# Cached keys of a two-branch attention kernel: read turned from DRAM, or read as rows and turned on the chip

## The chip, the cores and the metric

The kernel runs on one core of a Trainium2 chip. The time is the device time of one execution, in microseconds (us), as the median of several runs. Everything is float32 in memory. The engines named below are TensorE (PE for its matmuls, PEld for its weight loads), VectorE (DVE), ScalarE (ACT) and SyncE (SP), which here only issues DMAs.

## What is computed

A two-layer encoder takes 1024 new frames (the prompt) and 8 running streams of 16 frames each (the samples), which also attend to 2048 cached frames. Cut to what matters here:

```python
def diff_attn_block(q, k, v, q_pos, k_pos, lam):      # branch A, 4 heads, two maps of 64 dims each
    s = jnp.einsum('bqhmd,bkhmd->mbhqk', q, k).astype(jnp.float32) * (HEAD_DIM ** -0.5)
    mask = (k_pos[None, :] // CHUNK) <= (q_pos[:, None] // CHUNK)
    p = jax.nn.softmax(jnp.where(mask, s, NEG_INF), axis=-1)
    w = p[0] - lam * p[1]
    return jnp.einsum('bhqk,bkhe->bqhe', w.astype(v.dtype), v)

def sb_attn_block(q, k, v, q_pos, k_pos):             # branch B, 8 heads of 64 dims
    z = jnp.einsum('bqhd,bkhd->bhqk', q, k).astype(jnp.float32) * (HEAD_DIM ** -0.5)
    mask = k_pos[None, :] < q_pos[:, None]
    log_fail = jnp.where(mask, jax.nn.log_sigmoid(-z), 0.0)
    after = lax.cumsum(log_fail, axis=3, reverse=True) - log_fail
    a = jnp.where(mask, jnp.exp(jax.nn.log_sigmoid(z) + after), 0.0)
    return jnp.einsum('bhqk,bkhd->bqhd', a.astype(v.dtype), v)

# samples: k_pos covers PAST_LEN + 16 frames, the keys are the cache and the 16 new ones
kd_all = jnp.concatenate([pk_da, kd], axis=1).reshape(b, n_past + t, DA_HEADS, 2, HEAD_DIM)
o_da = diff_attn_block(qd, kd_all, vd_all, q_pos, k_pos, lam)
```

A matmul sums over the 128 partitions. For the scores of a query against keys, the keys must therefore lie with their 64 or 128 dims across the partitions, and the cache stores each key frame as a row of 512 numbers (4 blocks of 128 dims).

## The kernel before, in words

Per layer there are three stages: a projection (`phase_project`), the attention (`phase_attention`) and a merge (`phase_merge`); a final norm ends the program. The projection and the merge are not touched.

The attention stage is a loop `h` of four passes, each over one block of 128 columns of the prompt's queries and keys. In a pass, one list of steps, written by `attention_steps` and the same for every engine, sets the order: each engine walks the list and issues only its own part, with semaphores between them. The list holds two kinds of work:

- the prompt: 16 items `n`, 8 of branch A and 8 of branch B, each one block of 128 queries against up to 1024 keys. An item is `scores` (PE, L753 and L755; 64 rows of the array per map), `functions` (ACT), `weights` (DVE; in branch B a running product along the keys, L964, and a product, L965, for each of two maps), `prob_t` (PE turns the weights in 128x128 blocks, L713; ACT or DVE copies each round of four blocks out of PSUM), `values` (PE, L774) and `out`.
- the samples: 4 items `i` a pass (two streams in branch A, two in branch B), each spread over four prompt items. The 2048 cached keys come in 4 pieces of 512, 1 MB each; `c_scores` multiplies a piece (PE, L738, four column tiles of 32), `c_functions` and `c_chunk` follow on ACT and DVE, and after the last piece `c_prob_t` and `c_values` (L800) run.

A round (`rounds`) is up to four transposes into one of two PSUM banks `tr`, taken in turn; round r waits until round r-2 is copied out. ACT copies the even rounds and DVE the odd ones. `merged` interleaves several lists of steps evenly. DVE and ACT each work strictly in the order of the list.

The cached keys come already turned: the host lays them out as dims by keys, so that `load_key_piece` (L612) brings 8 KB of contiguous bytes to each partition of `k_in`, and `c_scores` reads `k_in[ch]` at once. The 16 new keys of each stream are turned once at the start of the stage: SP loads all 128 new rows of both branches into `q_nat`, PE turns them (L698, 8 transposes beside the 8 of the queries), DVE keeps them in `kz` (L907), and before each sample item DVE copies the 16 keys of its stream into `ckn` (L933), behind the copy of its queries into `qzc`.

The two copies and the key operand of the scores in the code before:

```python
nc.vector.tensor_copy(qzc[:, :, :], src).then_inc(S["cqz_ready"], 1)
new = kz[i // 2][:, bass.ds(h * 2 - 2 + i % 2, 1), :, :].rearrange("p a c t -> p (a c) t")
nc.vector.tensor_copy(ckn[:, :, :], new).then_inc(S["cqz_ready"], 1)
...
keys = ckn if ch == NEW else k_in[ch]
```

## Time and profile before

| | |
|---|---|
| median of 3 runs | 3387.55 us (3381.83 to 3389.7) |
| the profiled execution | 3387.55 us, span 3384.8 us |
| mean granted clock of TensorE | 0.888 |
| PE busy | 2959.9 us, 87% of the span, 17504 matmuls |
| PEld busy | 2178.7 us, 64% |
| DVE busy | 1394.5 us, 41% |
| ACT busy | 869.3 us, 26% |
| DMA | 516.29 MB, mean 153 GB/s; 239025 packets |

The span is one execution from its first instruction to its last. "Busy" is the time in which at least one instruction of the engine was under way. The granted clock is the share of TensorE's full speed: 1.0 is 2.4 GHz and 0.5 is 1.2 GHz, and a value between is a mean over both. In the timeline a row stands for several instructions of one kind in a row: its time reaches to the end of the last, which overlaps the start of the next row, so that what a group costs is read from its start to the next row's start.

### The profile page before, as it was taken

How to read it: one execution, taken by the hardware profiler on the slowest of the kernel's cores; microseconds unless marked ns; L12 is line 12 of the kernel's file. 1: busy time of each engine (PE TensorE's matmuls, PEld its weight loads, DVE VectorE, ACT ScalarE, POOL GpSimd, SP SyncE). 2: the span in 40 equal slices, each digit the busy share in tenths (PEclk: the TensorE clock that was granted, in tenths of full speed). 3: DMA queues.
4: the chain of work that ended last, by engine and by line, in shares of the span. 5: the costliest groups of instructions: out<-in, count | busy, mean ns of one | idle time of the engine just before them, and what ended most of it. 6: DMA issues, size and time to landing. Idle time of an engine off the chain costs nothing. (4 is left out here: it accounts for less than half of the span.)

```text
span 3384.8 us, 46707 instructions
## 1 busy us (share of the span) xinstructions
PE 2959.9 (87%) x17504; PEld 2178.7 (64%) x17504; DVE 1394.5 (41%) x2163; ACT 869.3 (26%) x1479; POOL 0.2 (0%) x4
## 2 busy tenths in 40 slices
PE   5999999888887878779889999997878888786895
PEld 4888888556454545568668888884554545455684
DVE  4521210155464546464364221002545546455543
ACT  3100211142342424220030011112424334342101
POOL 0000000000000000000000000000000000000000
PEclk9999999787877889789989999997878887877898
DMA  5322221464646655253242222216655564644444
GB/s 181 140 88 83 99 99 47 167 225 169 215 170 207 219 200 213 93 196 129 92 160 103 100 96 74 99 47 219 225 174 202 203 201 165 213 182 159 149 138 161
DMA packets 239025, 516.29 MB, mean 153 GB/s; under 512 B 18593, under 2 KB 89377, under 8 KB 216225
## 3 DMA queue, kind: packets, MB, share of 16 engines
q1 hardware_dynamic: 238832, 513.72, 43.1%
q8 instruction: 122, 2.00, 0.2%
q14 instruction: 71, 0.57, 0.0%
HBM read 433.43 MB, written 84.93 MB: 153 GB/s over the span
## 5 line engine op out<-in xcount | busy, mean ns | idle before, releaser
L185 PE MATMUL A_acc<-A_w_hi,A_ht_hi 128*128 128x512 f32 x1728 | 675.4, 391 | 5.9 <-DVE A_w_lo L326 5.9
L185 PE MATMUL A_acc<-A_w_hi,A_ht_lo 128*128 128x512 f32 x1728 | 673.9, 390 | 0.0
L185 PE MATMUL A_acc<-A_w_lo,A_ht_hi 128*128 128x512 f32 x1728 | 673.7, 390 | 0.0
L753 PE MATMUL B_sc<-B_kt,B_qt 64*128 64x512 f32 (+3 forms) x768 | 388.0, 619 | 14.0 <-DVE B_kt L917 7.7
L185 PEld LDWEIGHTS A_acc<-A_w_hi,A_ht_hi 128*128 128x128 f32 x1728 | 325.5, 188 | 73.8 <-issue 6.6
L185 PEld LDWEIGHTS A_acc<-A_w_hi,A_ht_lo 128*128 128x128 f32 x1728 | 325.3, 188 | 67.7
L185 PEld LDWEIGHTS A_acc<-A_w_lo,A_ht_hi 128*128 128x128 f32 x1728 | 325.5, 188 | 67.1
L753 PEld LDWEIGHTS B_sc<-B_kt,B_qt 64*128 64x128 f32 x768 | 148.6, 223 | 224.9 <-issue 188.5
L774 PE MATMUL B_ov<-B_nat_v,B_wt 128*128 128x64 f32 (+1 forms) x1728 | 257.3, 309 | 17.0 <-ACT B_wt L845 17.0
L774 PEld LDWEIGHTS B_ov<-B_nat_v,B_wt 128*128 128x128 f32 x1728 | 243.1, 223 | 24.8 <-issue 24.8
L231 ACT ACTIVATE A_w_hi<-A_w_raw 128x2048 fp32r<-128x2048 f32 x48 | 89.4, 1908 | 467.4 <-PE A_acc L185 463.9
L713 PE MATMUL B_tr<-ident,B_ew 128*128 128x128 f32 x864 | 166.1, 323 | 26.2 <-DVE B_wt L917 15.9
L326 DVE TENSOR_TENSOR A_w_lo<-A_w_raw,A_w_hi 128x2048 fp32r<-128x2048 f32 x48 | 107.9, 2289 | 195.0 <-ACT A_w_hi L231 194.9
L738 PE MATMUL B_csc<-B_k,B_qzc 128*32 128x512 f32 x1024 | 168.7, 737 | 13.8 <-DVE B_co_st L1016 12.7
L964 DVE TENSOR_TENSOR_SCAN B_surv<-B_fun 128x255 f32<-128x255 f32 (+7 forms) x128 | 172.3, 1346 | 0.0
L373 DVE COPY A_stage<-A_acc 128x512 f32<-128x512 f32 x72 | 49.7, 691 | 295.6 <-PE A_acc L185 265.9
L938 DVE TENSOR_REDUCE B_stats<-B_sc 128x1 f32<-128x256 f32 (+7 forms) x128 | 96.9, 757 | 138.6 <-PE B_sc L755 138.6
L713 PEld LDWEIGHTS B_tr<-ident,B_ew 128*128 128x128 f32 x864 | 115.8, 165 | 53.8 <-issue 49.4
L845 ACT ACTIVATE B_wt<-B_tr 128x512 f32<-128x512 f32 (+3 forms) x160 | 84.0, 525 | 251.1 <-PE B_tr L713 250.8
L755 PEld LDWEIGHTS B_sc<-B_masks_r 128*128 128x128 f32 x256 | 55.7, 218 | 143.8 <-issue 137.9
L861 ACT ACTIVATE B_ew<-B_sc,B_stats 128x256 f32<-128x256 f32 (+7 forms) x128 | 94.8, 740 | 170.1 <-DVE B_stats L938 170.0
L800 PE MATMUL B_csc<-B_v,B_pt 128*32 128x128 f32 x4096 | 135.0, 284 | 2.5 <-issue 2.5
(134 smaller groups left out, 3247.8 us busy)
## 6 DMA issues: line engine op xcount, KB each, us to landing
B_k<-in_cache_da_k SPq DMA_DIRECT2D x64, 1024.0 KB, 4.8
B_v<-in_cache_da_v SPq DMA_DIRECT2D x64, 1024.0 KB, 9.3
B_k<-in_cache_sb_k SPq DMA_DIRECT2D x64, 1024.0 KB, 5.0
B_v<-in_cache_sb_v SPq DMA_DIRECT2D x64, 1024.0 KB, 8.9
A_w_raw<-in_w_in SPq DMA_DIRECT2D x48, 1024.0 KB, 5.5
tmp_gates<-A_stage SPq DMA_DIRECT2D x72, 256.0 KB, 2.0
D_gate<-tmp_gates SPq DMA_DIRECT2D x72, 256.0 KB, 3.6
D_w_raw<-in_w_merge SPq DMA_DIRECT2D x32, 512.0 KB, 5.7
```

What stands on the lines that cost most here:

```text
L185: last = nc.tensor.matmul(acc[:, i % RING, :], h[:, k, t * P:(t + 1) * P], w[:, b, k, :], start=(n == 0), stop=(n == 3 * KC - 1))
L231: nc.scalar.activation(w_hi[:, blk_buf(blk), half * HALF:(half + 1) * HALF, :], w_raw[:, half, :].rearrange("p (k c) -> p k c", k=HALF), A ...
L326: nc.vector.tensor_tensor(w_lo[:, b, half * HALF:(half + 1) * HALF, :], w_raw[:, half, :].rearrange("p (k c) -> p k c", k=HALF), w_hi[:, b ...
L713: last = nc.tensor.transpose(tr[:, r % 2, j * P:(j + 1) * P], block_, ident[:, :])
L738: last = nc.tensor.matmul(csc[32 * c:32 * c + 32, 0:w], qzc[:, c, :], keys[:, c, :], start=True, stop=not masked)
L753: nc.tensor.matmul(sc[:, m, c:e], qkt[0][m * HD:(m + 1) * HD, qb * P:(qb + 1) * P], qkt[1][m * HD:(m + 1) * HD, c:e], start=True, stop=(e ...
L774: last = nc.tensor.matmul(ov[:, cols], wt[:, u, j * P:(j + 1) * P], nat_v[a][:, j, cols], start=(j == 0), stop=(j == qb))
L800: last = nc.tensor.matmul(csc[32 * c:32 * c + 32, 0:P], pt[:, j, 32 * c:32 * c + 32], v_in[s][:, j % PIECE, c * P:(c + 1) * P], start=(j = ...
L845: nc.scalar.activation(dst, src, ACT.Copy, scale=1.0 if scale is None else scale).then_inc(S["f_a"], 1)
L861: nc.scalar.activation(e, z, ACT.Exp, scale=-1.0, bias=stats[n % 2][:, m:m + 1], accum_out=stats[n % 2][:, 2 + m:3 + m]).then_inc(S["s_fre ...
L938: nc.vector.tensor_reduce(out=stats[n % 2][:, m:m + 1], in_=sc[:, m, 0:(n + 1) * P], axis=AX.X, op=ALU.min)\
L964: step_(nc.vector.tensor_tensor_scan(out_, in_, in_, 1.0, ALU.mult, ALU.bypass))
```

## The change

The host no longer turns the cached keys; they arrive as rows, like the values. `load_key_piece` now brings 4 rows of 2 KB to each partition. On the chip, each piece is turned by four rounds of four 128x128 transposes (`key_t`), one round for each block of 128 dims, and copied by ACT and DVE in turn into one of two new buffers `ckt`, which `c_scores` reads. The 16 new keys of a stream are loaded for each item into `k_new`, turned by one more round of four small transposes (`new_key_t`) and copied straight into `ckn`. The loads and transposes of new keys at the start of the stage, `kz` and its copies go away. The rounds for the piece of an item n are merged with the item's first group of steps (weights of n, scores and functions of n+1, values of n-1). A key buffer is now free for the next load when its last round is turned, no longer when the scores are done.

```diff
@@ attention_steps @@
         s = NPIECE - 1 - q
+        keys = [(rounds, "key_t", i, s, c) for c in range(NC)]
+        if q == 0:
+
+            keys.insert(1, (rounds, "new_key_t", i))
...
-        merged(work)
+        merged(keys, work)
@@ phase_attention, buffers @@
-        k_in = [sbuf(f"B_k{s}", [P, NC, BLK]) for s in range(4)]
+        k_in = [sbuf(f"B_k{s}", [P, PIECE, BLK]) for s in range(4)]
+        ckt = [sbuf(f"B_ckt{p}", [P, NC, BLK]) for p in range(2)]
-        kz = [sbuf(f"B_kz{a}", [P, B, NC, DEC_SEQ]) for a in range(2)]
+        k_new = sbuf("B_kn", [DEC_SEQ, BLK])
@@ SP @@
-                    new = dram["k_da" if a == 0 else "k_sb"]
-                    sp.dma_start(q_nat[:, 1, a * BLK:(a + 1) * BLK], new[l, SEQ:SEQ + P, :]).then_inc(S["q_in"], 16)
...
-                        if kind == "c_scores" and step[2] != NEW:
-                            _, i, s = step
+                        if kind == "key_t" and step[3] == NC - 1:
+
+                            _, i, s, _, r = step
                             if not (last and i == CITEMS - 1):
-
-                                sp.wait_ge(S["c_qk"], h * NCH + (chunk_of(i, s) + 1))
+                                turned(sp, h, r)
                                 load_key_piece(*of(h, i + 1), s)
+                                if s == NPIECE - 1:
+
+                                    turned(sp, h, new_key[i])
+                                    load_new(*of(h, i + 1), k_new, "k", S["kn_in"])
@@ PE @@
+                        elif kind == "key_t":
+                            _, i, s, c, r = step
+                            if (s, c) == (NPIECE - 1, 0):
+
+                                bank_free(r + 1)
+                                pe.wait_ge(S["kn_in"], (h * CITEMS + i + 1) * 16)
+                            bank_free(r)
+                            if c == 0:
+                                pe.wait_ge(k_sems[s], (h * CITEMS + i + 1) * 16)
+                            transpose_round(r, [k_in[s][:, j, c * P:(c + 1) * P] for j in range(PIECE)])
+                        elif kind == "new_key_t":
+                            for j in range(NC):
+                                last = nc.tensor.transpose(tr[:, r % 2, j * DEC_SEQ:(j + 1) * DEC_SEQ], k_new[:, j * P:(j + 1) * P],
+                                                           ident[0:DEC_SEQ, 0:DEC_SEQ])
+                            last.then_inc(S["turned"], 1)
...
-                                pe.wait_ge(k_sems[ch], (h * CITEMS + i + 1) * 16)
+                                copied(pe, h, last_key[i, ch])
...
-                            keys = ckn if ch == NEW else k_in[ch]
+                            keys = ckn if ch == NEW else ckt[(4 * i + NPIECE - 1 - ch) % 2]
@@ copies on ACT and DVE @@
+                elif kind == "key_t":
+                    _, i, s, c, r = step
+
+                    t = 4 * i + NPIECE - 1 - s - 2
+                    used = chunk_of(t // 4, NPIECE - 1 - t % 4) + 1
+                    eng.wait_ge(S["c_qk"], h * NCH + used)
+                    turned(eng, h, r)
+                    copy(ckt[t % 2][:, c, :], tr[:, r % 2, :])
@@ DVE @@
-                    nc.vector.tensor_copy(kz[a][:, :, :, :], tr[:, a, :].rearrange("p (c b t) -> p b c t", c=NC, b=B)).then_inc(S["kz_ready"], 1)
...
-                            nc.vector.tensor_copy(ckn[:, :, :], new).then_inc(S["cqz_ready"], 1)
@@ host @@
-        "cache_da_k": turned(cache_da_k),
+        "cache_da_k": c(cache_da_k).reshape(DEPTH, DEC_BATCH, PAST_LEN, WIDTH),
```

How the order moves, on the two engines that the argument speaks of. First PE in branch B, at the group of steps of prompt item 14: the scores of item 15 (`B_sc`, against `B_kt`) and the values of item 13 (`B_ov`). Before:

```order
L750 REGISTER_ALU
L753 MATMUL B_sc<-B_kt,B_qt 128x512 x2
L755 MATMUL B_sc<-B_masks_r 128x128
L750 REGISTER_ALU
L753 MATMUL B_sc<-B_kt,B_qt 128x512 x2
L755 MATMUL B_sc<-B_masks_r 128x128
L768 REGISTER_ALU
L774 MATMUL B_ov<-B_nat_v,B_wt 128x64 x12
```

and now, where `B_tr<-ident,B_k` are the transposes of a cached piece:

```order
L718 MATMUL B_tr<-ident,B_k 128x128 x4
L771 REGISTER_ALU
L774 MATMUL B_sc<-B_kt,B_qt 128x512 x2
L776 MATMUL B_sc<-B_masks_r 128x128
L718 MATMUL B_tr<-ident,B_k 128x128 x4
L771 REGISTER_ALU
L774 MATMUL B_sc<-B_kt,B_qt 128x512 x2
L776 MATMUL B_sc<-B_masks_r 128x128
L588 REGISTER_ALU
L718 MATMUL B_tr<-ident,B_k 128x128 x8
L789 REGISTER_ALU
L795 MATMUL B_ov<-B_nat_v,B_wt 128x64 x12
```

One round of the piece now stands ahead of each of the two scores and two rounds stand between the scores and the values.

Then DVE in branch B, at the weights of item 14 (`B_surv` is the running product, `B_ew` the weights, once for each map). Before:

```order
L961 REGISTER_ALU
L964 SCALAR_TENSOR_TENSOR B_surv<-B_fun 128x895
L76 REGISTER_ALU
L965 TENSOR_TENSOR B_ew<-B_surv,B_ew 128x896
L961 REGISTER_ALU
L964 SCALAR_TENSOR_TENSOR B_surv<-B_fun 128x895
L76 REGISTER_ALU
L965 TENSOR_TENSOR B_ew<-B_surv,B_ew 128x896
L988 REGISTER_ALU
L989 COPY B_csurv<-B_csurv 128x1
```

and now, where `B_ckt` is the buffer of turned keys:

```order
L990 REGISTER_ALU
L993 SCALAR_TENSOR_TENSOR B_surv<-B_fun 128x895
L76 REGISTER_ALU
L994 TENSOR_TENSOR B_ew<-B_surv,B_ew 128x896
L990 REGISTER_ALU
L993 SCALAR_TENSOR_TENSOR B_surv<-B_fun 128x895
L76 REGISTER_ALU
L994 TENSOR_TENSOR B_ew<-B_surv,B_ew 128x896
L584 REGISTER_ALU
L948 COPY B_ckt<-B_tr 128x512
L1017 REGISTER_ALU
```

DVE's first copy of a key round stands behind both maps of the weights, and ahead of the running product over the sample's previous piece.

## Rows read from the trace of the kernel before

**Rows 1.** The page, busy us (share of the span) xinstructions of each engine.

```profile
PE 2959.9 (87%) x17504; PEld 2178.7 (64%) x17504; DVE 1394.5 (41%) x2163; ACT 869.3 (26%) x1479; POOL 0.2 (0%) x4
```

**Rows 2.** Busy time by stage; columns: window, length, engines with instruction counts, PEclk, DMA share, GB/s.

```profile
640.00:1440.00 800.00, 658.71 (x5080) 411.51 (x5080) 415.17 (x707) 290.83 (x540) 0.00 (x0) 0.80 0.56 197
...
2320.00:3105.00 785.00, 659.38 (x5080) 408.26 (x5080) 409.77 (x695) 289.35 (x537) 0.00 (x0) 0.80 0.56 195
```

**Rows 3.** The same view, the four passes of the head loop in layer 0.

```profile
664.00:854.00 190.00, 164.14 (x1238) 102.62 (x1238) 98.08 (x164) 68.20 (x127) 0.00 (x0) 0.79 0.62 215
...
1048.00:1240.00 192.00, 159.67 (x1280) 100.38 (x1280) 101.85 (x173) 72.87 (x136) 0.00 (x0) 0.84 0.60 208
...
sum 766.00, PE 647.03 PEld 403.49 DVE 401.89 ACT 284.70 POOL 0.00; mean PE 161.76 PEld 100.87 DVE 100.47 ACT 71.18 POOL 0.00
```

**Rows 4.** Waits of PE in that loop: total us, times, longest.

```profile
PE B_tr L713 <- issue: 23.5, 6, 6.2
PE B_tr L713 <- DVE B_pt L917: 15.0, 19, 3.1
```

**Rows 5.** Timeline of PE: start us, us, line, operation, count, idle before.

```profile
887.16 1.55 PE L753 MATMUL B_sc<-B_kt,B_qt 64*128 64x512 f32 x4
...
965.52 2.93 PE L753 MATMUL B_sc<-B_kt,B_qt 64*128 64x512 f32 x4
...
1004.93 0.60 PE L713 MATMUL B_tr<-ident,B_probs 128*128 128x128 f32 x4
...
1010.18 1.06 PE L738 MATMUL B_csc<-B_k,B_qzc 128*32 128x512 f32 x8
...
1015.45 0.66 PE L713 MATMUL B_tr<-ident,B_ew 128*128 128x128 f32 x4
1016.04 1.08 PE L800 MATMUL B_csc<-B_v,B_pt 128*32 128x128 f32 x32
...
1030.27 3.81 PE L713 MATMUL B_tr<-ident,B_probs 128*128 128x128 f32 x16
1033.88 4.14 PE L774 MATMUL B_ov<-B_nat_v,B_wt 128*128 128x64 f32 x32
```

**Rows 6.** Busy time by stretches of the clock, second pass of the loop.

```profile
849.50:877.80 28.30, 19.43 (x65) 9.62 (x65) 7.63 (x22) 7.36 (x19) 0.00 (x0) 0.58 0.62 202
877.80:942.70 64.90, 58.11 (x448) 33.91 (x446) 39.12 (x73) 32.72 (x64) 0.00 (x0) 1.00 0.69 237
...
949.50:963.20 13.70, 11.96 (x182) 8.14 (x180) 8.09 (x14) 4.88 (x8) 0.00 (x0) 1.00 0.49 169
963.20:997.30 34.10, 31.93 (x107) 18.65 (x111) 17.02 (x27) 11.29 (x18) 0.00 (x0) 0.50 0.42 156
```

**Rows 7.** The same stretches, the work on tile B_tr alone.

```profile
942.70:949.50 6.80, 3.62 (x17) 2.84 (x16) 1.28 (x3) 1.15 (x2) 0.50 0.20 77
...
963.20:997.30 34.10, 5.63 (x22) 4.30 (x22) 1.43 (x4) 2.39 (x4) 0.50 0.42 156
```

**Rows 8.** By tile, B_tr: min/median/max ns of one.

```profile
L917 DVE COPY B_pt<-B_tr x96: 269/691/693, 708.3 to 3088.9; 128x512 f32<-128x512 f32 x80, 16x128 f32<-16x128 f32 x16
L845 ACT ACTIVATE B_pt<-B_tr x64: 248/597/659, 708.7 to 3087.9; 128x512 f32<-128x512 f32 x48, 16x128 f32<-16x128 f32 x16
```

**Rows 9.** By tile, B_surv.

```profile
L964 DVE TENSOR_TENSOR_SCAN B_surv<-B_fun x128: 403/1342/2284, 727.1 to 3068.8; 128x127 f32<-128x127 f32 x16, 128x255 f32<-128x255 f32 x16, 128x383 f32<-128x383 f32 x16, 128x511 f32<-128x511 f32 x16
L965 DVE TENSOR_TENSOR B_ew<-B_surv,B_ew x128: 291/758/1226, 727.5 to 3071.1; 128x128 f32<-128x128 f32 x16, 128x256 f32<-128x256 f32 x16, 128x384 f32<-128x384 f32 x16, 128x512 f32<-128x512 f32 x16
```

**Rows 10.** DMA issues: KB each, median us to landing.

```profile
B_k<-in_cache_da_k SPq DMA_DIRECT2D x64, 1024.0 KB, 4.8
B_v<-in_cache_da_v SPq DMA_DIRECT2D x64, 1024.0 KB, 9.3
```

**Rows 11.** Timeline of PE, the start of the attention stage.

```profile
648.81 1.97 PE L698 MATMUL B_tr<-ident,B_fun 128*128 128x128 f32 x8 [12.59 <-DMA B_fun<-out_k_sb]
...
655.12 1.11 PE L713 MATMUL B_tr<-ident,B_nat_q 128*128 128x128 f32 x4 [1.05 <-DVE B_kz L907]
```

More of the change, by code:

```diff
@@ L551, in phase_attention @@
         F = (S["f_a"], S["f_v"])
+        new_key = {s[1]: s[-1] for s in STEPS if s[0] == "new_key_t"}
+        last_key = {s[1:3]: s[-1] for s in STEPS if s[0] == "key_t"}
         last_slice = {s[1]: s[-1] for s in STEPS if s[0] == "slice_t"}
@@ L569, in phase_attention @@
                     + [(S[f"ost{k}"], 16 * ITEMS // 4) for k in range(4)] + [(S[k], 16 * NC * 2) for k in ("cost0", "cost1")]
-                    + [(S[k], 16 * CITEMS) for k in ("vn_in",)] + [(s, 16 * CITEMS) for s in k_sems + v_sems])
+                    + [(S[k], 16 * CITEMS) for k in ("kn_in", "vn_in")] + [(s, 16 * CITEMS) for s in k_sems + v_sems])
         def chunk_of(i, ch):
@@ L615, in load_value_piece, with load_new @@
                     sp.dma_start(v_in[s][:, :, :], piece(dram["cache_da_v" if i < 2 else "cache_sb_v"][l], h, i, s)).then_inc(v_sems[s], 16)
-                def load_new_values(h, i):
+                def load_new(h, i, dst, kind, sem):
                     row = bass.ds((h * 2 - 2 + i % 2) * DEC_SEQ + SEQ, DEC_SEQ)
-                    sp.dma_start(v_new[:, :], dram["v_da" if i < 2 else "v_sb"][l, row, :]).then_inc(S["vn_in"], 16)
+                    sp.dma_start(dst[:, :], dram[kind + ("_da" if i < 2 else "_sb")][l, row, :]).then_inc(sem, 16)
                 def load_slice(h, dst, src, sem):
@@ L690, in _ @@
             def _(pe):
-                pe.wait_ge(S["q_in"], 64)
-                for kind in range(2):
-                    for a in range(2):
-                        if kind == 1:
-                            pe.wait_ge(S["qz_ready"], a + 1)
-                        for c in range(NC):
-                            last = nc.tensor.transpose(tr[:, a, c * P:(c + 1) * P],
-                                                       q_nat[:, kind, a * BLK + c * P:a * BLK + (c + 1) * P], ident[:, :])
-                        last.then_inc(S["q_tr"], 1)
-                pe.wait_ge(S["kz_ready"], 2)
+                pe.wait_ge(S["q_in"], 32)
+                for a in range(2):
+                    for c in range(NC):
+                        last = nc.tensor.transpose(tr[:, a, c * P:(c + 1) * P], q_nat[:, 0, a * BLK + c * P:a * BLK + (c + 1) * P], ident[:, :])
+                    last.then_inc(S["q_tr"], 1)
+                pe.wait_ge(S["qz_ready"], 2)
                 pe.wait_ge(S["masks_ready"], 1)
@@ L823, in copy_round @@
                     copy(qkt[which][:, half * BLK:(half + 1) * BLK], tr[:, r % 2, :], -SCALE if which == 0 else None)
+                elif kind == "key_t":
[5 more added lines that the diff above has]
+                    copy(ckt[t % 2][:, c, :], tr[:, r % 2, :])
+                elif kind == "new_key_t":
+                    i = step[1]
+                    eng.wait_ge(S["c_qk"], h * NCH + (chunk_of(i - 1, NEW) + 1))
+                    turned(eng, h, r)
+                    copy(ckn[:, :, :], tr[:, r % 2, 0:NC * DEC_SEQ].rearrange("p (c k) -> p c k", c=NC))
                 elif kind == "prob_t":
@@ L904, in _ @@
                         ins.then_inc(S["zero_set"] if u == 0 else S["qz_ready"], 1)
-                for a in range(2):
-                    dve.wait_ge(S["q_tr"], a + 3)
-                    nc.vector.tensor_copy(kz[a][:, :, :, :], tr[:, a, :].rearrange("p (c b t) -> p b c t", c=NC, b=B)).then_inc(S["kz_ready"], 1)
                 dve.wait_ge(S["zero_set"], 5)
                 dve.wait_ge(S["qz_ready"], 2)
-                dve.wait_ge(S["kz_ready"], 2)
                 with dve.Fori(1, NC + 1) as h:
@@ L1427 @@
     rows = lambda a, n: c(np.broadcast_to(np.asarray(a)[:, None], (DEPTH, P) + np.asarray(a).shape[1:])) if n else a
-    def turned(keys):
-        k = np.asarray(keys).reshape(DEPTH, DEC_BATCH * NPIECE, BLK, NC, P)
-        return c(k.transpose(0, 1, 4, 3, 2))
     w = np.asarray(w_in).reshape(DEPTH, 2, KC // 2, P, NBLK, BLK)
@@ L1447 @@
     dram = {k: nc.dram_tensor("in_" + k, v.shape, F32, kind="ExternalInput").ap() for k, v in arrays.items()}
-    for k in ("cache_da_v", "cache_sb_v"):
+    for k in ("cache_da_k", "cache_da_v", "cache_sb_k", "cache_sb_v"):
         dram[k] = dram[k].rearrange("l b (s j p) c -> l (b s) p j c", p=P, j=PIECE)
```

17 lines of the change are left out of this document (9 added, 8 removed).

## Prediction

> **What bounds the kernel now.** I read the page's totals first: the reader is to see that PE, at 87% of the span, is the only engine near its limit, while DVE and ACT stand at 41% and 26% [rows 1]. Then the windows by stage. The change touches the attention alone, once a layer; there PE is busy 658.7 of 800 us in one layer and 659.4 of 785 in the other, at a granted clock of 0.80, with DVE near 415 us, ACT near 290 and the DMA engines at 0.56 [rows 2]. The two layers are alike, so one of them is read closely and counted twice. Its four passes take 191.5 us each (766 / 4), of which PE is busy 161.8 and idle 29.7, at a clock of 0.79 to 0.84 [rows 3]; I take 0.81. The longest idle time of PE lies ahead of the slices that open a pass, 23.5 us in 6 places, where no new work is put; the waits on a copy of a transposed block come to a few us a pass [rows 4]. So nearly every added us of PE work is a us of time, and the question is at which clock it runs.
>
> **What a transpose costs.** At the full clock a round of four transposes, between other work, takes 0.59 us from its start to the next row's (1015.45 to 1016.04). At the half clock 16 of them in one run take 3.61 us (1030.27 to 1033.88), so 0.90 a round. Where rounds follow each other without other work they go at the pace of banks and copies: eight rounds from 1004.93 to 1010.18, 0.66 each [rows 5]. That other work suffers more from the clock is seen in the scores: the same four matmuls take 1.55 us at 887.16 and 2.93 at 965.52 [rows 5], where the clock is 1.00 and 0.50 [rows 6], a ratio of 1.9. For the mix with transposes (0.90 / 0.59 = 1.5) I take 1.8.
>
> **The change part by part.**
> - Added on PE: 64 pieces a layer (16 a pass), each four rounds, so 64 rounds of four transposes a pass, 2048 transposes in all: 64 x 0.59 = 37.8 us a pass in time of the full clock. The four rounds of new keys a pass add about 1 us (estimated at under half a full round, their matmuls having 16 columns). Together 38.8.
> - The clock. With a half-clock share c of the busy time, a busy us holds (1 - c) + c / 1.8 us of full-clock work. Now c = 2 x (1 - 0.81) = 0.38, so a pass holds 161.8 x 0.831 = 134.5 us of such work; with the new rounds 173.3. Where c stays 0.38, the pass is busy 208.5 us. But the half-clock stretches are not idle ones: from 963.2 to 997.3 PE is busy 31.9 of 34.1 us at 0.50, on scores that use 64 of 128 rows and values of 64 columns, with only 22 transposes among 107 matmuls [rows 6, 7]. And from 942.7 to 949.5 all 17 matmuls are transposes [rows 7], after which the clock is 1.00 [rows 6]. The new rounds put four full-array blocks of work into just these places: the start of a pass (28.3 us at 0.58) and the large items of branch B. I expect the two long slow stretches to lose about half, the short ones around the sample's last rounds to stay, and take c = 0.25: 173.3 / 0.889 = 195.0 us busy a pass, 33.2 more than now.
> - Copies: 32 more a pass on DVE at 0.69 us and 32 on ACT at 0.60 [rows 8], 22 and 19 us. DVE then has some 123 of about 227 us, ACT 90. They are hidden under PE's work, with one exception: in branch B the first key copy on DVE stands behind both maps of the weights. For the largest item these are 2 x (2.28 + 1.23) = 7.0 us [rows 9]. PE reaches the third key round after two scores (2 us each by 1.55 for a smaller one) and two rounds (1.2), some 5.2 us, and waits for that bank, about 1.8 us. Four or five items of a pass are near that size; less what other DVE waits shrink, +3 us a pass. Bounds: -6 (PE's present waits for copies covered by new work) and +16 (each of the 64 rounds waits 0.25 us more).
> - The scores of a piece now wait for the copies of its last round. Prompt transposes stand between the two, so this costs nothing; were they absent it would be one copy, 0.69 us, 64 times a layer, which lies within the +16.
> - Loads: the pieces keep their bytes but come as 2 KB rows, as the values do. Those land in 9.3 us where the keys' 8 KB runs land in 4.8 [rows 10]. A buffer is refilled once it has been turned, three prompt items before the next use, some 40 us, at a DMA share of 0.56; nothing. The small load of new keys sits in the same SP queue just behind the piece's own wait, already met; nothing.
> - Removed: DVE's copy into `ckn` ahead of each sample item, whose place the copy of the queries keeps; nothing. At the start of the stage two loads, 8 transposes and two copies go: from 648.81 to 655.12 there are 6.3 us [rows 11], of which about 2.5 fall away, 5 us for both layers.
>
> The sum: 8 passes x (33.2 + 3) = 290, less 5: +285 us. The profiled execution took 3387.55 us, which is also the median, so the forecast is 3672 us.
>
> A rule of the skill speaks against the clock's part of this. The page shows a stretch of nothing but transposes, after which the clock is full [rows 6, 7]. The Trainium skill (TensorE: Matmul & The Clock Gate, section "Part 4: PE-mode transpose") says that transposes do not count as activity for the clock in the way that matmuls do; by it the rounds would thin out what counts, and the sum would be that of the third rival below. The trace speaks against it in this one stretch.
>
> **The rivals.**
> 1. The clock stays as it is, c = 0.38: 46.7 + 3 a pass, +398 - 5 = +393, 3780 us. For it: slow stretches last although PE is busy, so it may be the kind of the surrounding work that holds them.
> 2. Banks and copies set the pace: each key round waits for a copy that stands behind other work on DVE. With c = 0.25 and +16 a pass: 8 x 49.2 - 5 = +389, 3776 us. For it: two rounds stand side by side in each item. Against it: on ACT the copies are quick, and every other round is ACT's.
> 3. The clock falls, c = 0.5: 173.3 / 0.778 = 222.8, +61 + 3 a pass, +507, 3895 us.
> 4. The other side, no slower than before: the new rounds lift the clock through the whole loop and fill PE's waits. At c = 0 a pass is busy 173.3 us; it decides where idle time then falls from 29.7 to under 18.2. The 23.5 us at the opening of passes (6 a pass) have no key round ahead of them and stay, and the waits for the sample's results are serial, so I see no more than 6 us to be filled: with c = 0.1, 173.3 / 0.956 = 181.3, +19.5 - 6, +103 in all, 3491 us, is the least I can argue for.
>
> **Chances and range.** The forecast's case, c from 0.15 (173.3 / 0.933, 3598 us) to 0.33 (173.3 / 0.853, 3737 us): 0.62. Rivals 1 and 2 together: 0.24. Rival 3: 0.04. A fuller clock than c = 0.15, but slower than before: 0.08. Rival 4: 0.02, half of it within 0.2%, which is about what a measurement of this kernel can tell from no change. So faster 0.01, same 0.01, slower 0.98. For 8 in 10 I go from 3560 to 3800 us.
>
> **What would show it.** The count of PE's matmuls rises by 2048 + 128 - 16 to 19664. The four passes of the loop take about 227 us each, PE busy 195 of them, at a granted clock near 0.87; the first rival shows 0.81, the third 0.75. The transposes of `B_k` stand at 0.59 us a round at the full clock. Waits of PE's transposes for DVE's copy into `ckt` come to 2 to 5 us a pass in branch B; at 15 or more the second rival holds. SP's loads of key pieces make nobody wait. The forecast is wrong in its main step if the passes gain less than 20 us or more than 55.

## The result and the profile after

The changed kernel takes 3616.93 us (median of 4 runs, 3588.51 to 3622.75) against 3388.62 us for the kernel before (4 runs): a ratio of 1.0667, 95% interval 1.0625 to 1.0709. That is +228 us, where +285 was forecast (3672, range 3560 to 3800).

The page of the changed kernel: engine totals, the granted clock of TensorE in 40 slices of the span, two rows of the costliest groups, and the two kinds of piece loads.

```profile
PE 3153.7 (87%) x19664; PEld 2367.0 (66%) x19664; DVE 1565.5 (43%) x2399; ACT 1003.8 (28%) x1751; POOL 0.2 (0%) x4
...
PEclk9999999888988889979989999999889899898898
...
L718 PE MATMUL B_tr<-ident,B_k 128*128 128x128 f32 x2048 | 335.8, 301 | 43.4 <-DVE B_ckt L948 27.3
...
B_k<-in_cache_da_k SPq DMA_DIRECT2D x64, 1024.0 KB, 5.3
B_v<-in_cache_da_v SPq DMA_DIRECT2D x64, 1024.0 KB, 9.6
```

Against [rows 1] the 2160 added matmuls of the forecast are there (17504 to 19664). PE's busy time grew by 194 us, DVE's by 171 and ACT's by 135, and the span by 223 (3384.8 to 3607.5). The page of the kernel before shows this line for the clock:

```profile
PEclk9999999787877889789989999997878887877898
```

The sevens of its two attention stages have become eights and nines. The group of the new transposes alone is busy for 335.8 us, more than PE gained in all. Part of the difference is that the time of a group overlaps its neighbours' in such rows, and part is that the old work became cheaper: the group of the prompt's scores is busy for 388.0 us on the page before and 343.2 on this one, with the same 768 matmuls. So the rows of the new instructions don't tell the price of the change; the windows over the whole loop do.

The windows view of the changed kernel, the four passes of layer 0 (columns as in [rows 2]; they answer to [rows 3]):

```profile
651.50:872.00 220.50, 185.95 (x1538) 123.33 (x1538) 123.06 (x202) 88.83 (x168) 0.00 (x0) 0.89 0.61 207
872.00:1093.00 221.00, 193.52 (x1492) 130.10 (x1496) 122.49 (x200) 88.84 (x168) 0.00 (x0) 0.86 0.49 163
...
sum 883.00, PE 751.82 PEld 500.46 DVE 491.99 ACT 355.23 POOL 0.00; mean PE 187.96 PEld 125.12 DVE 123.00 ACT 88.81 POOL 0.00
```

The same view, the whole loop as one window, of the kernel before:

```profile
655.10:1425.20 770.10, 654.51 (x5064) 408.51 (x5064) 404.89 (x688) 287.78 (x536) 0.00 (x0) 0.81 0.56 195
```

and of the changed kernel:

```profile
651.50:1534.50 883.00, 751.82 (x6152) 500.46 (x6152) 491.99 (x807) 355.23 (x672) 0.00 (x0) 0.89 0.51 173
```

By these two rows a pass takes 220.75 us instead of 192.5 (a quarter of each): +28.2, of which +24.3 are busy time of PE and +3.9 idle time, while the clock went from 0.81 to 0.89. Eight times 28.2, less the 3.6 us by which the loop begins earlier in each layer, is 219 us, next to 223 in the span.

The waits of PE in the loop of layer 0, changed kernel (total us, times, longest):

```profile
PE B_tr L718 <- DVE B_ckt L948: 44.0, 40, 4.6
...
PE B_csc L759 <- DVE B_qzc L962: 9.8, 12, 0.9
PE B_tr L718 <- ACT B_ckt L880: 9.5, 11, 1.1
...
PE B_tr L718 <- DVE B_pt L948: 5.5, 17, 0.4
```

and rows of the same view of the kernel before that stand beside those of [rows 4]:

```profile
PE B_csc L738 <- DVE B_ckn L933: 13.9, 16, 0.9
...
PE B_ov L774 <- ACT B_wt L845: 8.5, 4, 2.1
PE B_tr L713 <- DVE B_wt L917: 8.0, 4, 2.0
...
PE B_csc L811 <- DVE B_osc L1010: 6.1, 4, 1.5
```

Waits for the copies of keys came (44.0 + 9.5 us, 13.4 a pass); waits for `B_pt` fell from 15.0 to 5.5, the 13.9 for `ckn` gave way to 9.8 for `qzc`, and of the last three rows shown of before the first and the third have no successor, while the second, `B_wt` by DVE, fell from 8.0 to 1.6. The row of 6.1 us for `B_osc` looks like the least of them. The experiments show that it is not.

### The profile page after: what moved, and what is told of

Read it like the earlier page. It is cut to its first block and busy times, and to the rows that moved or that the text cites. A ratio compares the mean times of both kernels' runs of the same rounds, so it can differ in the third digit from the quotient of the medians.

```text
span 3607.5 us, 52841 instructions
## 1 busy us (share of the span) xinstructions
PE 3153.7 (87%) x19664; PEld 2367.0 (66%) x19664; DVE 1565.5 (43%) x2399; ACT 1003.8 (28%) x1751; POOL 0.2 (0%) x4
## 5 line engine op out<-in xcount | busy, mean ns | idle before, releaser
L718 PE MATMUL B_tr<-ident,B_k 128*128 128x128 f32 x2048 | 335.8, 301 | 43.4 <-DVE B_ckt L948 27.3
L774 PE MATMUL B_sc<-B_kt,B_qt 64*128 64x512 f32 (+3 forms) x768 | 343.2, 556 | 7.7 <-DVE B_kt L948 7.7
L718 PEld LDWEIGHTS B_tr<-ident,B_k 128*128 128x128 f32 x2048 | 240.7, 152 | 162.4 <-issue 59.5
L948 DVE COPY B_ckt<-B_tr 128x512 f32<-128x512 f32 x272 | 186.8, 687 | 138.7 <-PE B_tr L718 138.1
L795 PE MATMUL B_ov<-B_nat_v,B_wt 128*128 128x64 f32 (+1 forms) x1728 | 231.1, 290 | 0.0
L795 PEld LDWEIGHTS B_ov<-B_nat_v,B_wt 128*128 128x128 f32 x1728 | 224.6, 209 | 0.0
L774 PEld LDWEIGHTS B_sc<-B_kt,B_qt 64*128 64x128 f32 x768 | 133.0, 201 | 125.4 <-issue 123.6
L759 PE MATMUL B_csc<-B_ckt,B_qzc 128*32 128x512 f32 x1024 | 157.8, 691 | 20.6 <-DVE B_co_st L1045 12.7
L718 PEld LDWEIGHTS B_tr<-ident,B_ew 128*128 128x128 f32 x864 | 98.6, 148 | 116.3 <-issue 59.3
L880 ACT ACTIVATE B_ckt<-B_tr 128x512 f32<-128x512 f32 x240 | 143.6, 598 | 71.4 <-PE B_tr L718 70.8
```

Source lines behind the costliest of these rows:

```text
L718: last = nc.tensor.transpose(tr[:, r % 2, j * P:(j + 1) * P], block_, ident[:, :])
L759: last = nc.tensor.matmul(csc[32 * c:32 * c + 32, 0:w], qzc[:, c, :], keys[:, c, :], start=True, stop=not masked)
L774: nc.tensor.matmul(sc[:, m, c:e], qkt[0][m * HD:(m + 1) * HD, qb * P:(qb + 1) * P], qkt[1][m * HD:(m + 1) * HD, c:e], start=True, stop=(e ...
L795: last = nc.tensor.matmul(ov[:, cols], wt[:, u, j * P:(j + 1) * P], nat_v[a][:, j, cols], start=(j == 0), stop=(j == qb))
L880: nc.scalar.activation(dst, src, ACT.Copy, scale=1.0 if scale is None else scale).then_inc(S["f_a"], 1)
L948: nc.vector.tensor_copy(dst, src).then_inc(S["f_v"], 1)
```

## The experiments

Times are medians in us. Each ratio is to the kernel before, run in the same session. Where an experiment says that keys come turned, the host lays them out as in the kernel before, the scores read them from `k_in`, and the rounds on the chip are extra work whose result is not read; the refill of a key buffer then waits for its scores again. These runs keep the change's part for new keys, and with it a swap of engines that is worth 86 to 111 us by itself when no other round is added (the last three runs). So they are compared with each other and with the changed kernel; their distance from the kernel before holds the swap as well.

### The transposes without their copies

All rounds of transposes as in the changed kernel, with keys that come turned; each copy of a round moves one column:

```diff
-                    copy(ckt[t % 2][:, c, :], tr[:, r % 2, :])
+                    copy(ckt[t % 2][:, c, 0:1], tr[:, r % 2, 0:1])
...
-                            keys = ckn if ch == NEW else ckt[(4 * i + NPIECE - 1 - ch) % 2]
+                            keys = ckn if ch == NEW else k_in[ch]
```

> All key rounds of the change run on TensorE, but the keys still come turned from DRAM and the scores read them from there, so each copy of a round is cut from 512 columns to 1. My theory: the cost of the change is the transposes on TensorE, partly paid back by a higher granted clock (0.89 against 0.81 in the passes), and the waits for 512-column copies add about 4 us a pass. Then this kernel is about 35 us below the changed one, near 3580 us, at a clock of 0.89 in the passes. Rival, that the copies set the pace: it falls by 100 us or more, to 3520 us or less.

Measured 3551.77, ratio 1.048 (1.0454 to 1.0505). The windows view, whole loop of layer 0:

```profile
651.30:1516.80 865.50, 758.88 (x6152) 513.74 (x6152) 420.86 (x807) 306.10 (x672) 0.00 (x0) 0.87 0.50 176
```

That is 65 us below the changed kernel, between the 35 of the theory and the 100 of the rival. The transposes with everything that they bring carry 161 of the 228 us, and the full copies the other 65. The clock is high without full copies too, so it isn't they that lift it.

### A quarter of the width

As above, but each transpose turns only 32 of the 128 dims: it still streams 128 columns through 128 rows, into 32 columns of the array.

```diff
-                            transpose_round(r, [k_in[s][:, j, c * P:(c + 1) * P] for j in range(PIECE)])
+                            for j in range(PIECE):
+                                last = nc.tensor.transpose(tr[0:32, r % 2, j * P:(j + 1) * P], k_in[s][:, j, c * P:c * P + 32], ident[:, :])
...
```

> As the run with cut copies, but each transpose takes only 32 of the 128 dims, so it loads 32 columns of weights and uses a quarter of the array while it streams the same 128 columns. My theory is that full-array work lifts the clock: here the clock stays at 0.80 to 0.82 in the passes, and the kernel is as slow as or slower than the one with full transposes although it does less, 3600 to 3660 us. Rival, that any busy TensorE lifts the clock: 0.88 or more, and 3560 us or less.

Measured 3511.45, ratio 1.036 (1.0333 to 1.0387). The windows view, same loop:

```profile
650.90:1505.30 854.40, 746.33 (x6152) 480.96 (x6152) 419.30 (x808) 303.48 (x672) 0.00 (x0) 0.88 0.51 178
```

The clock stays at 0.88. My reason for its rise was that the new rounds are full-array work; by that, a quarter of the width should have given most of the rise back. It gave back none, and the time even fell by 40 us, with PE's weight loads at 481 us instead of 514. The reason falls, and the numbers are those of the rival; the next runs show that not just any busy TensorE lifts the clock.

### One transpose a round, and three short ones

With keys that come turned and one-column copies, once a single full transpose in each round, in place of four:

```diff
+                            transpose_round(r, [k_in[s][:, 0, c * P:(c + 1) * P]])
```

> One full transpose in each key round instead of four, copies of one column, keys turned in DRAM: what the rounds cost beyond the transposes themselves. If the cost is proportional to transposes, a quarter of 161 us is 40 us: 3430 us. If each round has a fixed price (semaphores, the switch between kinds of work) it is more: 3450 to 3490 us. Clock in the passes 0.82 to 0.84.

and once four again, but three of them on 32 of the 128 keys (32 rows, 32 streamed columns):

```diff
+                            last = nc.tensor.transpose(tr[:, r % 2, 0:P], k_in[s][:, 0, c * P:(c + 1) * P], ident[:, :])
+                            for j in range(1, PIECE):
+                                last = nc.tensor.transpose(tr[:, r % 2, j * P:j * P + 32], k_in[s][0:32, j, c * P:(c + 1) * P], ident[0:32, 0:32])
...
```

> As the run with one-column copies, but three of the four transposes of each round take only 32 of the 128 keys, so they load 128 columns of weights into 32 rows of the array and stream 32 columns instead of 128; the first of each round stays full. The run with 32 dims in place of 128 kept the raised clock, so my first theory (full-array work lifts it) fell. New theory: what lifts the clock is how many columns stream through how many rows, and the width does not matter; here that falls to about a third of it, so the clock in the passes is near that of the run with one transpose a round, 0.82 to 0.85. Rival, any busy TensorE lifts the clock: 0.88 or more as in the run with four full transposes.

Measured 3555.28, ratio 1.0516 (1.0474 to 1.0557), for one transpose, and 3877.19, ratio 1.1466 (1.1412 to 1.152), for the short ones. Both expectations missed: one transpose a round came 65 us above the dearer case and just below the clock that I had put, and three short ones beside it pull the clock to 0.70, where one case had 0.82 to 0.85 and the other 0.88. The windows view of the loop with one transpose a round:

```profile
650.50:1505.40 854.90, 728.25 (x5384) 455.91 (x5384) 419.49 (x807) 305.45 (x672) 0.00 (x0) 0.81 0.51 178
```

with one full and three short ones:

```profile
650.60:1665.60 1015.00, 930.96 (x6152) 604.79 (x6152) 422.64 (x808) 307.08 (x672) 0.00 (x0) 0.70 0.43 150
```

and the page's row of the short ones:

```profile
L741 PE MATMUL B_tr<-ident,B_k 32*128 32x32 f32 x1536 | 228.0, 262 | 0.0
```

Three of four transposes, 1536 of them, cost nothing that can be measured: with them (3551.77) and without them (3555.28) the intervals overlap. The clock is why: 0.87 with all four, 0.81 with one. Made short, the same 1536 instructions cost 322 us, 94 more than the 228.0 for which they are themselves busy, since the clock falls to 0.70 and the old work slows (a matmul of the prompt's values takes 383 ns in the mean instead of 323). Here a transpose that does a sixteenth of the work is far dearer than a full one. Rows and streamed columns were made fewer together, so their effects aren't told apart.

### The copies

One transpose a round, with the full copy of 512 columns:

```diff
-                            transpose_round(r, [k_in[s][:, j, c * P:(c + 1) * P] for j in range(PIECE)])
+                            transpose_round(r, [k_in[s][:, 0, c * P:(c + 1) * P]])
```

> As the run with one transpose a round, but with copies of 512 columns in full. Four transposes with full copies came 65 us above four with one-column copies. Theory: the copies' price is DVE's place in the order of branch B and does not depend on the transposes: 50 to 80 us above the run with one transpose and one-column copies. Rival, the copies cost only together with the transposes' own time: 30 us or less above it.

Measured 3660.31, ratio 1.0819 (1.077 to 1.0868). The windows view:

```profile
651.40:1562.10 910.70, 769.15 (x5384) 481.12 (x5384) 490.46 (x807) 353.13 (x672) 0.00 (x0) 0.76 0.48 167
```

Beside the run with one-column copies (3555.28) the full copies cost 105 us here, more than the 50 to 80 that I allowed and more than the 65 among four transposes. The two rows show both parts: PE's idle time went from 126.7 to 141.6 us in this layer (length less busy), its busy time from 728 to 769, at a clock of 0.76 instead of 0.81. Most of the price of the waits is paid in the clock. This run has only a quarter of the changed kernel's new transposes, and is slower than it (1.0819 against 1.0667, intervals apart).

Then the changed kernel with all copies of key pieces on ACT, the other rounds as before:

```diff
-    COPIER = [r % 2 for r in range(ROUNDS)]
+    key_rounds = {s[-1] for s in STEPS if s[0] == "key_t"}
+    COPIER = [0 if r in key_rounds else r % 2 for r in range(ROUNDS)]
```

> The changed kernel with all copies of key rounds on ACT and none on DVE. In its profile TensorE waits 44 us a layer on DVE's copies into the turned buffer, and 9.5 us on ACT's. My theory: the waits come from DVE's copies standing behind the weights of branch B; on ACT half of them go, so 20 to 60 us less than the changed kernel, 3560 to 3600 us. Rival: ACT's own order waits for the same weights, the waits only change their name, 3610 to 3625 us.

Measured 3540.66, ratio 1.0442 (1.039 to 1.0493): 76 us faster than the changed kernel, more than the 20 to 60 of the theory. The waits of PE:

```profile
PE B_tr L719 <- ACT B_ckt L881: 20.1, 45, 1.1
...
PE B_tr L719 <- ACT B_wt L881: 18.4, 16, 2.3
```

The 53.5 us of waits for key copies in the loop are 20.1 here, and ACT's copies of weights come later in exchange. The time is that of one-column copies (1.0442 and 1.048, overlapping), so what the copies cost in the changed kernel is their place in DVE's order. Which place is read from the timelines, and it is mostly not the one that the forecast named. That one, in a large item of branch B of the changed kernel; first DVE's timeline (start, us):

```profile
1044.65 1.09 DVE L994 TENSOR_TENSOR B_ew<-B_surv,B_ew 128x896 f32<-128x896 f32 x1
1045.66 0.68 DVE L948 COPY B_ckt<-B_tr 128x512 f32<-128x512 f32 x1
```

and PE's:

```profile
1045.39 0.62 PE L718 MATMUL B_tr<-ident,B_k 128*128 128x128 f32 x4
1046.40 0.66 PE L718 MATMUL B_tr<-ident,B_k 128*128 128x128 f32 x4 [0.39 <-DVE B_ckt L948]
```

The copy ends at 1046.34, behind the second map's product, and PE's fourth key round goes at 1046.40, after 0.39 us. The longest wait stands elsewhere, in a small item of branch B, 4.56 us once in each pass. DVE's timeline and then PE's:

```profile
981.47 2.30 DVE L1029 TENSOR_REDUCE B_cstats<-B_probs 128x1 f32<-128x2064 f32 x1
983.68 0.68 DVE L948 COPY B_ckt<-B_tr 128x512 f32<-128x512 f32 x1
```

```profile
984.51 0.66 PE L718 MATMUL B_tr<-ident,B_ew 128*128 128x128 f32 x2 [4.56 <-DVE B_ckt L948]
```

DVE's second key copy of the item stands behind the running product of the sample's piece and a minimum over 2064 scores of a sample of branch A (2.30 us), and PE waits for the bank with the next turn of the prompt's weights, not with a key round.

### The order of the rounds

The changed kernel with all key rounds of an item ahead of its other work:

```diff
-        merged(keys, work)
+        merged(keys)
+        merged(work)
```

> The changed kernel with the four key rounds of an item ahead of its other steps and not merged with them, so DVE copies its two before the weights. My theory: the 44 us a layer of waits on DVE's key copies fall under 20, but the rounds run at the pace of banks (0.66 us and not 0.59) and the weights start about 1.5 us later, so 3590 to 3625 us. Rival: delayed weights cost more than the waits did, 3640 us or more.

Measured 3783.21, ratio 1.118 (1.1112 to 1.1248). My theory was 158 us or more below that, and the rival came true. The waits of PE, from 660 to 1548 us, most of the loop:

```profile
PE B_tr L719 <- ACT B_wt L881: 45.0, 18, 6.1
```

The rounds delay the scores, by those ACT's functions and DVE's weights, and PE waits up to 6.1 us for the copies of turned weights, a row that had 3.9 us in the kernel before and 6.2 in the changed one. The clock in the loop is 0.83, where the changed kernel has 0.89. Spreading the rounds, as the change does, is worth some 170 us.

### Loads of 2 KB rows

The kernel before, with only the layout in DRAM changed: keys come as rows and are not turned, so the samples' scores are taken against wrong numbers.

```diff
-        "cache_da_k": turned(cache_da_k),
+        "cache_da_k": c(cache_da_k).reshape(DEPTH, DEC_BATCH, PAST_LEN, WIDTH),
...
```

> The kernel before with only the layout of the loads changed: the cached keys come as rows of 2 KB and are not turned, so the samples' scores are taken against wrong keys. My theory and my prediction: the loads are hidden, so no change, 3380 to 3395 us, with landings of 5 to 9 us. Rival, a slower transfer shows: over 3400 us and waits of TensorE for B_k.

Measured 3387.43 against 3395.98, ratio 0.9989 (0.9957 to 1.0021): no change, as the forecast said of the loads.

### Transposes at the opening of a pass

The kernel before with four rounds of transposes of `ident` ahead of each pass, copied by one column:

```diff
+    for k in range(4):
+        rounds("warm_t")
     merged(slice_in(0))
```

> The kernel before, with 16 transposes of the identity (four rounds, one column copied of each, result unused) at the opening of each pass. My theory: in the half-clock stretch at a pass's start (28 us at 0.58) they bring the rise forward; they cost 3.7 us a pass and give back 8 to 10, so 3340 to 3360 us and a clock of 0.84 in the passes. Rival, transposes do not count for the clock: the clock stays at 0.81 and the time rises by 8 x 3.7 = 30 us to 3418 us.

Measured 3386.34, ratio 0.9987 (0.9957 to 1.0017): no change, neither the gain of the theory nor the 30 us more of the rival. Where the 16 transposes a pass were won back wasn't looked into. The timeline of PE and then the windows view at the start of the second pass:

```profile
850.59 3.46 PE L717 MATMUL B_tr<-ident 128*128 128x128 f32 x15 [6.95 <-issue]
```

```profile
850.00:856.00 6.00, 3.65 (x16) 3.24 (x16) 0.16 (x1) 0.34 (x2) 0.00 (x0) 0.50 0.61 225
856.00:884.00 28.00, 25.91 (x86) 11.90 (x86) 10.39 (x28) 9.92 (x25) 0.00 (x0) 0.57 0.44 136
```

The added transposes run behind the idle time of the opening (6.95 us) and not in it. The 28 us behind them have a clock of 0.57; the 28.3 us of [rows 6], which begin in the idle time, have 0.58. So one burst of dense work ahead of this stretch of light work (scores on 64 rows, values of 64 columns) doesn't lift its clock. In the changed kernel key rounds stand inside the same stretch, and in the second pass it isn't lifted either, by the windows view:

```profile
870.00:898.00 28.00, 24.36 (x91) 15.39 (x91) 8.42 (x21) 9.28 (x23) 0.00 (x0) 0.50 0.53 171
```

55 of these 91 matmuls are transposes. In the other three passes the 28 us from the first slice on have 0.67 to 0.76, where the kernel before has 0.56 to 0.64.

### New keys alone, and a swap of the two copiers

The part of the change for new keys, with pieces that come turned; one transpose of `ident` stands ahead of the four small ones in each round:

```diff
-        keys = [(rounds, "key_t", i, s, c) for c in range(NC)]
-        if q == 0:
-            keys.insert(1, (rounds, "new_key_t", i))
+        keys = [(rounds, "new_key_t", i)] if q == 0 else []
...
+                            nc.tensor.transpose(tr[:, r % 2, 0:P], ident[:, :], ident[:, :])
```

> Only the new keys' part of the change, with one transpose of the identity ahead of each of the 32 small rounds: loaded, turned and copied for each sample item; the cached keys come turned as before. Theory: 5 us saved at the start of the two stages, 32 rounds at 0.3 to 0.5 us added: 3385 to 3405 us, no change that can be told. Rival, the small load or its round stalls TensorE by 1 us or more each: 3420 us or more.

Measured 3301.59, ratio 0.9769 (0.9728 to 0.9811): 86 us faster than before, where the forecast had next to nothing for this part (about 1 us more a pass, 5 less at the start), and this run's own theory 3385 to 3405. One more round for each sample item shifts the count of rounds: the rounds behind the queries of the first and the third sample item change their copier, ACT for DVE and back, and the next item's shift undoes it. By the list of steps these are 17 of the 64 rounds of a pass. That can be done with no other edit, in the kernel before:

```diff
-    COPIER = [r % 2 for r in range(ROUNDS)]
+    COPIER, shift = [], 0
+    for s in STEPS:
+        if s[0] == "c_queries":
+            shift += 1
+        elif s[0].endswith("_t"):
...
+            COPIER.append((s[-1] + shift) % 2)
```

> The kernel before with nothing but another share of the copies: the engine that copies a round (ACT or DVE) is swapped after each sample item's queries, as one more round per sample item swaps it; no work is added or removed. The new keys' part alone came out at 3302 us against 3388 before, where I had put it at no change. Theory: not the new keys but this swap did it, because ahead of the samples' output DVE no longer has a 0.69 us copy in front of `osc`, a 1.5 us wait of TensorE goes, and the clock does not fall to its half level for 34 us behind it: 3295 to 3325 us, clock 0.85 or more in the passes. Rival: the removed copy of the new keys on DVE and the start of the stage did it: 3380 to 3395 us here.

Measured 3267.64 (6 runs, 3255.09 to 3286.62) against 3378.41, ratio 0.969 (0.9649 to 0.973): 111 us faster than before, below the 3295 to 3325 of the theory, and the fastest of all versions. The windows view, whole loop of layer 0:

```profile
654.40:1358.70 704.30, 595.19 (x5064) 371.41 (x5064) 401.29 (x683) 288.43 (x540) 0.00 (x0) 0.89 0.61 213
```

PE has the same 5064 matmuls and is busy 59.3 us less, at 0.89 instead of 0.81. Where the clock came from is read at the samples' output. The kernel before, DVE's timeline:

```profile
961.26 0.69 DVE L917 COPY B_wt<-B_tr 128x512 f32<-128x512 f32 x1 [4.01 <-PE B_tr L713]
...
962.35 0.35 DVE L1010 TENSOR_SCALAR B_osc<-B_csc,B_cstats 128x128 f32<-128x128 f32 x1
```

and PE's, same place:

```profile
962.75 0.43 PE L811 MATMUL B_csc<-B_osc,pair_sum 128*64 128x128 f32 x2 [1.52 <-DVE B_osc L1010]
```

DVE copies a round of the prompt's weights (0.69 us) before it forms `osc`, PE waits 1.52 us, and 0.4 us after this matmul starts, the clock is 0.50 for 34.1 us [rows 6]. The loop of layer 0 has four such waits, one a pass, and each is followed within 2.4 us by such a stretch; the windows view of the kernel before shows the other three:

```profile
768.60:799.30 30.70, 28.98 (x99) 17.92 (x101) 14.92 (x24) 11.09 (x18) 0.00 (x0) 0.50 0.39 141
...
1161.10:1178.20 17.10, 15.73 (x58) 9.35 (x55) 8.71 (x14) 6.14 (x12) 0.00 (x0) 0.50 0.56 212
1345.50:1379.50 34.00, 32.03 (x107) 18.65 (x111) 16.95 (x27) 11.29 (x18) 0.00 (x0) 0.50 0.32 120
```

The runs with rows from DRAM and with transposes at the opening have the same four waits, and behind each 17 to 34 us at 0.50. With the fourth of [rows 6] PE is busy 108.7 us in the stretches of the kernel before. At the full clock, by the scores' ratio of 1.9 [rows 5], I estimate 57.2: 51.5 us a layer. With the swap, the same place in the timeline of PE:

```profile
937.83 0.66 PE L719 MATMUL B_tr<-ident,B_ew 128*128 128x128 f32 x4
938.42 0.43 PE L817 MATMUL B_csc<-B_osc,pair_sum 128*64 128x128 f32 x2
```

and in the windows view behind it:

```profile
947.80:951.20 3.40, 2.98 (x13) 1.13 (x13) 1.78 (x3) 0.96 (x2) 0.00 (x0) 0.50 0.99 368
951.20:975.00 23.80, 22.20 (x136) 14.10 (x133) 19.96 (x26) 13.83 (x21) 0.00 (x0) 1.00 0.27 96
```

No wait, and 3.4 us at the half clock instead of 34.1. The clock still falls, 9.4 us behind this matmul and with no such wait ahead of it, but it comes back at once; the other three passes have a stretch of 3.4 us each too. In the run with new keys alone, which has the same copiers and no such wait, these stretches last 3 to 10 us. So the wait is not needed for a fall of the clock; what goes with it, in these traces, is that the fall lasts. The four short stretches take about 6 us a layer off the estimate, and the waits themselves (6.1 us) come back to it: some 52 us a layer, 103 in both. That the swap gains 111 us is measured. That it gains them through this wait is read from the traces and fits in size, but no run took this wait away alone, and 17 copies a pass change their engine.

### Pieces turned on the chip, new keys as before

The other part of the change: the key rounds of the pieces stay, the new keys are turned at the start of the stage again (`kz`, `ckn`). Its core:

```diff
-        if q == 0:
-            keys.insert(1, (rounds, "new_key_t", i))
...
+                            new = kz[i // 2][:, bass.ds(h * 2 - 2 + i % 2, 1), :, :].rearrange("p a c t -> p (a c) t")
+                            nc.vector.tensor_copy(ckn[:, :, :], new).then_inc(S["cqz_ready"], 1)
```

> The other part of the change alone: the cached pieces are turned on the chip as in the changed kernel, the new keys stay in `kz` as before, so each item has four rounds more and no swap of engines comes of them. If the two parts add up, 3617 + 86 = 3703 us. Rival: with the transposes in between, the swap has nothing left to give, and this is at the changed kernel's 3600 to 3630 us.

Measured 3627.39 against 3378.41, ratio 1.0734 (1.0696 to 1.0773). Were the two parts to add, it would be 86 us above the changed kernel, 3703. It is 10 above it, and the two intervals meet: the rival's case. The clock of its loop is 0.87, with no swap in it, so the key rounds of the pieces lift it from 0.81 by themselves. Its trace has the wait of the kernel before again, in the timeline of PE:

```profile
1015.84 0.43 PE L820 MATMUL B_csc<-B_osc,pair_sum 128*64 128x128 f32 x2 [1.52 <-DVE B_osc L1027]
```

but in the windows view not what followed it:

```profile
1016.80:1020.20 3.40, 3.40 (x13) 1.33 (x14) 3.37 (x3) 1.44 (x3) 0.00 (x0) 0.50 1.01 373
1020.20:1068.00 47.80, 42.03 (x328) 29.05 (x330) 37.16 (x49) 22.37 (x37) 0.00 (x0) 1.00 0.36 122
```

The clock falls for 3.4 us behind the same wait, at the first scores and key rounds, and is full again. Of the four such waits of this loop two are followed by 3.4 us at the half clock and two by none. So with the pieces' transposes in place the long stretches behind the wait are gone already, and the two gains don't add.

## Why the prediction held, and where it missed

- **PE is the bound, and nearly all of the cost is PE's busy time.** Right: 24.3 of 28.2 us a pass.
- **What a round costs.** The term "64 x 0.59 = 37.8 us", with new keys 38.8, was too large. By the prediction's own formula a pass held 163.6 x (0.62 + 0.38 / 1.8) = 136.0 us of full-clock work before, and 188.0 x (0.78 + 0.22 / 1.8) = 169.6 after (c = 0.22 from a clock of 0.89): 33.6 us, or about 0.52 a round. The timeline of PE in the changed kernel shows why:

```profile
1001.98 0.66 PE L718 MATMUL B_tr<-ident,B_k 128*128 128x128 f32 x4
1002.57 1.34 PE L774 MATMUL B_sc<-B_kt,B_qt 64*128 64x512 f32 x4
...
1004.01 0.62 PE L718 MATMUL B_tr<-ident,B_k 128*128 128x128 f32 x4
1004.56 1.34 PE L774 MATMUL B_sc<-B_kt,B_qt 64*128 64x512 f32 x4
...
1006.00 1.06 PE L718 MATMUL B_tr<-ident,B_k 128*128 128x128 f32 x8
1006.89 1.34 PE L795 MATMUL B_ov<-B_nat_v,B_wt 128*128 128x64 f32 x11
```

At the full clock a round takes 0.59 us, 0.55, and 0.45 where two follow each other (0.89 for both). I had priced all of them by one row of the dearest kind, and the pair of rounds between scores and values stood in the order that I read. (For the same reason my ratio of 1.5 for transposes compared unlike rows: where rounds follow each other it is 0.90 / 0.45 = 2.) This is the larger part of the miss: with 38.8 and c = 0.25 the formula gives 196.6 us busy from the measured base, with 33.6 it gives 190.8.

- **The clock rises.** Right in sign, and near in size: 0.89 where 0.87 was forecast. That is the rest, 190.8 to 188.0. The nearness is partly luck. I had expected the two long slow stretches of the second pass to lose about half each: the one in the large items of branch B is gone, and the one at the opening has 0.50 for 28 us, no better than its 0.58 before. The new keys' swap, which the sum left out, adds at most the step from 0.87 to 0.89. The rival in which it stays at 0.81 (3780 us) and the one in which it falls are out.
- **The reason for its rise.** Wrong in part. "Full-array blocks of work" lift the clock, said the prediction; a quarter of the array's columns lifts it as well (0.88). Made short in rows and columns, the same instructions pull it down (0.70). What in the instructions does it stays open.
- **The rule on transposes.** The clock rose when nothing but transposes was added: 0.81 with one in a round, 0.87 with four. The Trainium skill (TensorE: Matmul & The Clock Gate, section "Part 4: PE-mode transpose") says that they don't count as activity for the clock in the way that matmuls do; by it more of them should not raise the clock. Over this loop they raised it, and the measurement decides. It is no rule for every place: the opening of the second pass has 55 transposes among 91 matmuls and a clock of 0.50.
- **Waits for DVE's copies.** This step missed in size and in place. "2 to 5 us a pass" is 11.0 (44.0 / 4), short of the 15 at which the second rival was to hold. The case that I described, a key copy behind both maps of a large item, was to cost 1.8 us in four or five items. Key rounds among the large items wait for DVE three times a pass, 0.35 to 0.39 us each; in the item shown above DVE copies the second round, and PE asks for that bank only with the fourth. In the largest item the wait is 2.43 us, ahead of a turn of weights. Of the other 7.5 us, 4.56 is the one wait behind the minimum over a sample's scores, which the prediction didn't have. The net idle time of +3.9 us a pass agrees with the forecast's 3 only because other waits went: `B_pt`, `B_osc`, `B_ov`. That is luck. These copies cost 65 us in time, part of it through the clock.
- **Loads.** Costed at nothing, rightly: no change in the run of their own, and 5.3 us to landing where 4.8 stood [rows 10], not the 9.3 of the values. That the keys' rows land so much sooner than the values, of the same row size, was not looked into.
- **New keys: "nothing", and 5 us less at the start.** The start is right (3.6 us a layer, forecast 2.5). The rest was the step that failed: alone, this part makes the kernel 86 us faster, because a round more changes which engine makes the copies behind it. The prediction counted the copies of each engine and not which of them stands ahead of a waiting instruction. It did not show in the sum because with the pieces' transposes in place the swap has almost nothing left to give (10 us, intervals meeting). That the sum came near is luck in this term.

## What to carry to other kernels

Price added TensorE work by the windows over the whole loop at their clock, not by the rows of the new instructions: here 1536 full transposes were free, and the same number of short ones cost 322 us. Before asking how much work an engine has, look at what stands ahead of each short wait of TensorE: a wait of 1.5 us in front of light work preceded 17 to 34 us at the half clock, in four of four places of the loop. And don't stop at the first engine's large operations: the dearest wait for a new copy stood behind a minimum that belonged to another list of steps. Where two engines share copies in turn, one round added or removed swaps them for all that follow until the next such change, so measure the swap by itself.

## What the hardware showed that was not expected

- Fewer or smaller matmuls can be slower: 3877.19 with three of four transposes at 32 rows, 3551.77 with all of them full, 3555.28 with the three left out.
- With the same 5064 matmuls in the loop, PE was busy 654.51 us at a clock of 0.81 and 595.19 at 0.89, by nothing but which of two engines makes some copies.
- The same 1.52 us wait was followed by 17.1 to 34.1 us at the half clock without key rounds, and by 3.4 us or none among them. Without the wait, the clock still fell in each pass, for 3.4 us.
- Open: what in a short transpose pulls the clock down, rows or streamed columns; why the opening of the second pass keeps its low clock among key rounds; and how much of the swap's 111 us goes through the one wait ahead of the samples' output.
